# The down projection as 2x2 block products of seven over 14 of 22 inner chunks

### What is the reference?

```python
def swiglu(h, w_gate, w_up, w_down):
    return (jax.nn.silu(h @ w_gate) * (h @ w_up)) @ w_down
...
    for l in range(DEPTH):                                   # DEPTH = 2
        h = modulate(rms_norm(x, ffn1_norm_g[l]), sh1, sc1)
        x = x + 0.5 * g1[:, None, :] * swiglu(h, ffn1_w_gate[l], ffn1_w_up[l], ffn1_w_down[l])
        h = modulate(rms_norm(x, mix_norm_g[l]), sh2, sc2)
        x = x + g2[:, None, :] * token_mixing(h, ...)
        h = modulate(rms_norm(x, ffn2_norm_g[l]), sh3, sc3)
        x = x + 0.5 * g3[:, None, :] * swiglu(h, ffn2_w_gate[l], ffn2_w_up[l], ffn2_w_down[l])
```

### What does the change do?

In 15 of the 16 passes the down stage takes inner chunks 0 to 13 as seven pairs: with a pair of output chunks and the two token tiles they form 2x2 blocks, and seven products of seven matmuls each replace eight. Chunks 14 to 21 are multiplied as before (`rest`). The weight sums (`dsum`) and the sums of the activations (`dt1`, `dt2`) are made by VectorE; the latter lie in the space of the normed input. Copies between banks are ScalarE's (`da`), seed adds VectorE's (`d6`, `dc`). Weights of the down projection come as 14 and 8 chunks in place of 11 and 11. The conditioning matmuls (`mod`) that stood in the down stage move to the gate and up stage. The weight sums of the next pass (`wsum` 0 and 1) stand ahead of the steps `dd` and `de`. The last pass keeps the plain down stage.

```diff
+    def wdq(self, v, i, h):
+        _, p, pr, dp = v
+        return self.sb(self.w("wd", p, pr, 0, 2 * dp + i, 0) + h * NPR * 256, BF16, NPR * 128)
+    def dsum(self, i):
+        return self.sb(oWS[2] + i * NPR * 256, BF16, NPR * 128)
...
+        if fc + 1 == NFC and not last:
+            yield "dsum", v(0)
         if fc + 1 < NFC and (fc > 0 or (p, pr) == ((0, 0, 0), 0)):
...
+        if not last:
+            if fc % 2 == 1 and 3 <= fc <= 2 * NPR + 1:
+                yield "dt1", p, pr, fc // 2 - 1
+            if fc + 2 == NFC:
+                yield "dt2", p, pr, 0
+            if fc + 1 == NFC:
+                yield "dt2", p, pr, 1
     assert not jobs
+    if not last:
+        yield "da", v(0)
+        yield "fc", q(NFC - 1)
+        yield "d2", v(0)
+        yield "fd", q(NFC - 1)
+        yield "dt2", p, pr, 2
+        yield "dp", v(0), nn, NPL, NPL + 4
+        yield "d6", v(0)
+        yield "dp", v(0), nn, NPL + 4, NFC
+        yield from done(0, 0)
+        yield "dt2", p, pr, 3
+        for dp in range(KP):
+            if dp > 0:
+                yield "da", v(dp)
+                yield "d2", v(dp)
+                yield from some(djobs, 1)
+                yield "d6", v(dp)
+                yield "dp", v(dp), nn, NPL, NFC
+                yield from done(2 * dp, 0)
+                yield from some(djobs, 2)
+            yield "dc", v(dp), nn
+            yield from done(2 * dp, 1)
+            if dp == 0:
+                yield from some(djobs, 1)
+            if dp + 1 < KP:
+                yield "dsum", v(dp + 1)
+            elif after:
+                yield "wsum", (after[0], after[1], 0)
+            yield "dd", v(dp), nn
+            yield from done(2 * dp + 1, 0)
+            if dp + 1 < KP:
+                yield from some(djobs, 2)
+            elif after:
+                yield "fa", (after[0], after[1], 0)
+                yield "wsum", (after[0], after[1], 1)
+            else:
+                yield "sa", nn, 2 * pr, DC - 1
+            yield "de", v(dp), nn
+            yield from done(2 * dp + 1, 1)
+            if dp < 2:
+                yield from some(djobs, 2)
+            if dp == 2:
+                yield from some(djobs, len(djobs))
+                if after:
+                    yield "hs", after[0], after[2], after[1]
+        if not after:
+            yield "d3", p[:2]
+            yield "st", nn, 2 * pr
+        yield "sa", nn, 2 * pr + 1, DC - 1
+        return
...
-    if 0 in dat:
-        yield from mod()
...
-    for dc in range(1, DC):
-        if dc in dat:
-            yield from mod()
+    for dc in range(1, 5):
         for ti in range(2):
-            if after and (dc, ti) == (DC - 1, 1):
-                yield "fa", (after[0], after[1], 0)
             yield from down(dc, ti, 0, NFC)
-            if after and (dc, ti) == (DC - 1, 0):
-                yield "wsum", (after[0], after[1], 0)
             yield from some(djobs, 2)
-            if not after and (dc, ti) == (DC - 1, 0):
-                yield "sa", nn, 2 * pr, dc
-        if dc == 5:
-            assert not djobs
-            if after:
-                yield "hs", after[0], after[2], after[1]
-            else:
-                yield "d3", p[:2]
-    if after:
-        yield "wsum", (after[0], after[1], 1)
...
-    yield "wsum", (after[0], after[1], 1)
+            if (t, dcn) == (3, 5):
+                yield "wsum", (after[0], after[1], 1)
...
+    def seven(self, ps, w, src, fresh):
+        for i in range(NPR):
+            w_i = w[:, i * 128:(i + 1) * 128]
+            if fresh:
+                x = self.pe.matmul(ps, lhsT=w_i, rhs=src(i), start=i == 0, stop=i == NPR - 1)
+            else:
+                x = self.onto(ps, w_i, src(i), i == NPR - 1)
+        return x
...
+    def rest(self, name, v, i, ti, j0, j1):
+        pe, k = self.pe, self.k
+        _, p, pr, dp = v
+        pe.wait_ge(*k.on("w", "wd", p, pr, 1, 2 * dp + i, 0))
+        if dp == 0:
+            pe.wait_ge(*k.on("a", (p, pr, j1 - 1), ti))
+        w = k.wd(p, pr, 1, 2 * dp + i)
+        for j in range(j0, j1):
+            x = self.onto(k.bank(name, v), w[:, j - NPL, :], k.abuf(j, ti), j == NFC - 1)
+        return x
...
+    def da(self, v):
+        pe, k = self.pe, self.k
+        _, p, pr, dp = v
+        pe.wait_ge(*k.on("w", "wd", p, pr, 0, 2 * dp, 0))
+        if dp == 0:
+            pe.wait_ge(*k.on("dt1", p, pr, NPR - 1))
+        self.room("e", v)
+        self.seven(k.bank("e", v), k.wdq(v, 0, 0), lambda i: k.abuf(2 * i, 0), True).then_inc(*self.tile("e1", v))
+        pe.wait_ge(*k.on("ds1", v))
+        self.room("f", v)
+        self.seven(k.bank("f", v), k.dsum(0), lambda i: k.abuf(2 * i, 1), True).then_inc(*self.tile("f5", v))
+    def d2(self, v):
+        pe, k = self.pe, self.k
+        _, p, pr, dp = v
+        pe.wait_ge(*k.on("seed", v))
+        self.seven(k.bank("e", v), k.wdq(v, 0, 1), lambda i: k.abuf(2 * i + 1, 0), False).then_inc(
+            *k.inc("pe_tile", ("mm", "e2", v), ("free", "w", "wd", p, pr, 0, 2 * dp, 0)))
+    def d6(self, v):
+        pe, k = self.pe, self.k
+        _, p, pr, dp = v
+        pe.wait_ge(*k.on("seed", v))
+        pe.wait_ge(*k.on("ds2", v))
+        if dp == 0:
+            pe.wait_ge(*k.on("dt2", p, pr, 1, 0))
+        self.seven(k.bank("k", v), k.dsum(1), lambda i: k.tmat(pr, 0, i), False).then_inc(*self.tile("k6", v))
+    def dp(self, v, nn, j0, j1):
+        x = self.rest("e", v, 0, 0, j0, j1)
+        if j1 == NFC:
+            x.then_inc(*self.tile("c11", v))
+    def dc(self, v, nn):
+        pe, k = self.pe, self.k
+        _, p, pr, dp = v
+        pe.wait_ge(*k.on("fadd", v))
+        if dp == 0:
+            pe.wait_ge(*k.on("dt2", p, pr, 2, 0))
+        self.seven(k.bank("k", v), k.wdq(v, 1, 0), lambda i: k.tmat(pr, 1, i), False).then_inc(*self.tile("k7", v))
+        pe.wait_ge(*k.on("ds4", v))
+        self.seven(k.bank("f", v), k.dsum(2), lambda i: k.abuf(2 * i + 1, 1), False).then_inc(*self.tile("f3", v))
+        self.rest("f", v, 0, 1, NPL, NFC).then_inc(*k.inc("pe_tile", ("mm", "c12", v), ("free", "w", "wd", p, pr, 1, 2 * dp, 0)))
+    def dd(self, v, nn):
+        pe, k = self.pe, self.k
+        _, p, pr, dp = v
+        pe.wait_ge(*k.on("c22", v))
+        if dp == 0:
+            pe.wait_ge(*k.on("dt2", p, pr, 3, 0))
+        self.seven(k.bank("k", v), k.wdq(v, 1, 1), lambda i: k.tmat(pr, 2, i), False).then_inc(
+            *k.inc("pe_tile", ("mm", "k4", v), ("free", "w", "wd", p, pr, 0, 2 * dp + 1, 0)))
+        self.rest("k", v, 1, 0, NPL, NFC).then_inc(*self.tile("c21", v))
+    def de(self, v, nn):
+        k = self.k
+        _, p, pr, dp = v
+        self.rest("e", v, 1, 1, NPL, NFC).then_inc(*k.inc("pe_tile", ("mm", "c22", v), ("free", "w", "wd", p, pr, 1, 2 * dp + 1, 0)))
...
+    def da(self, v):
+        act, k = self.act, self.k
+        self.room("ps", "k", v)
+        act.wait_ge(*k.on("mm", "e1", v))
+        act.activation(out=k.bank("k", v), in_=k.bank("e", v), func=AF.Copy).then_inc(*k.inc("act_seed", ("seed", v)))
+        self.room("tmp", "s5", v)
+        act.wait_ge(*k.on("mm", "f5", v))
+        act.activation(out=k.tmp("s5", v), in_=k.bank("f", v), func=AF.Copy).then_inc(*k.inc("act_s5", ("s5", v)))
...
+        above = pass_above(q[0], pr)
+        if above and fc < 3:
+            dve.wait_ge(*k.on("mm", ("k7", "k7", "f3")[fc], ("d",) + above + (KP - 1,)))
...
+    def dt1(self, p, pr, i):
+        dve, k = self.dve, self.k
+        dve.wait_ge(*k.on("a", (p, pr, 2 * i), 0))
+        dve.wait_ge(*k.on("a", (p, pr, 2 * i), 1))
+        b11, b12 = k.abuf(2 * i, 0), k.abuf(2 * i, 1)
+        dve.tensor_tensor(out=b12, in0=b12, in1=b11, op=ALU.subtract).then_inc(*k.inc("dve_dt", ("dt1", p, pr, i)))
+    def dt2(self, p, pr, g):
+        dve, k = self.dve, self.k
+        def t2(i, n):
+            dve.wait_ge(*k.on("dt1", p, pr, i + n - 1))
+            dve.tensor_tensor(out=k.tsum(pr, 0, i, n), in0=k.apair(i, n, 1, 1), in1=k.apair(i, n, 0, 1), op=ALU.subtract).then_inc(
+                *k.inc("dve_dt", ("t2", p, pr, i)))
+        def t3(i, n, of):
+            dve.wait_ge(*k.on("t2", p, pr, of))
+            return dve.tensor_tensor(out=k.tsum(pr, 1, i, n), in0=k.tsum(pr, 0, i, n), in1=k.apair(i, n, 0, 0), op=ALU.subtract)
+        def t4(i, n, of):
+            dve.wait_ge(*k.on("t2", p, pr, of))
+            return dve.tensor_tensor(out=k.tsum(pr, 2, i, n), in0=k.apair(i, n, 1, 0), in1=k.tsum(pr, 0, i, n), op=ALU.subtract)
+        if g == 0:
+            dve.wait_ge(*k.on("mm", "f3", (p, pr, NFC - 3)))
+            t2(5, 2)
+            t3(5, 1, 5)
+        elif g == 1:
+            dve.wait_ge(*k.on("mm", "f5", (p, pr, NFC - 1)))
+            t2(0, 4)
+            t2(4, 1)
+            t3(0, 3, 0).then_inc(*k.inc("dve_dt", ("dt2", p, pr, 1, 0)))
+            dve.wait_ge(*k.on("mm", "e2", (p, pr, NFC - 1)))
+            t4(0, 3, 0)
+        elif g == 2:
```

(138 more changed lines are left out.)

71 lines of the change are left out of this document (47 added, 24 removed).

### What does the profiler show before the change?

How to read it: one execution, slowest core, us unless ns; L and a number is a source line. 1 busy time by engine, 2 the same in 40 slices (tenths; PEclk the granted TensorE clock), 3 DMA queues, 4 the chain that set the end, 5 groups by cost and what they waited for, 6 DMA issues and landing times.

```text
span 5588.2 us, 87900 instructions; the slowest of 8 cores (5577.5 to 5588.2 us)
## 1 busy us (share of the span) xinstructions
PE 5381.8 (96%) x26549; PEld 2474.6 (44%) x27066; DVE 3485.1 (62%) x6220; ACT 2193.8 (39%) x3499; POOL 680.1 (12%) x1082
## 2 busy tenths in 40 slices
PE   5999999999999999999999999999999999999998
PEld 2444444444444444444444444444444444444443
DVE  5565657755656565675675656677556555667665
ACT  4333433433333343343443334344333333434433
POOL 0111301010110130000000012000000002100000
PEclk8999999999999999999999999999999999999999
DMA  7654434355554443544664441234445444133456
GB/s 153 106 97 100 79 66 90 79 102 88 90 101 81 101 73 67 106 72 83 131 145 80 81 94 34 55 80 73 83 80 85 82 79 90 31 59 76 80 89 129
DMA packets 167056, 484.74 MB, mean 87 GB/s; under 512 B 16592, under 2 KB 16848, under 8 KB 166608
## 3 DMA queue, kind: packets, MB, share of 16 engines
q0 software_dynamic: 131040, 410.12, 42.4%
q1 hardware_dynamic: 35568, 68.99, 3.7%
HBM read 847.16 MB, written 33.55 MB: 158 GB/s over the span
## 4 chain that ended last, share of the span: by engine, by line
PE 89%; DVE 4%; issue 3%; DMA 1%; ACT 1%; SPq 0%; DVEq 0%; another core or an unknown queue 0%; ACTq 0%; POOL 0%; POOLq 0%
PE ps L943 33%; PE ps L1017 21%; PE ps L1190 6%; PE ps L963 5%; PE ps L955 5%; PE ps L1049 4%; PE ps L1264 3%; PE ps L1063 3%; PE ps L1121 2%; PE ps L1208 2%; PE ps L1200 1%; PE ps L1083 1%; DMA arena<-wmodt 1%; PE ps L1036 1%; DVE arena L1822 1%
## 5 line engine op out<-in xcount | busy, mean ns | idle before, releaser
L943 PE MATMUL ps<-arena 128*128 128x512 bf16 x8792 | 2036.7, 379 | 33.6 <-DVE ps L1679 16.3
L943 PEld LDWEIGHTS ps<-arena 128*128 128x128 bf16 x8960 | 875.1, 98 | 1091.7 <-issue 43.8
L1017 PE MATMUL ps<-arena 128*128 128x512 bf16 x5517 | 1223.9, 379 | 8.9 <-DMA arena<-wd 2.5
L1017 PEld LDWEIGHTS ps<-arena 128*128 128x128 bf16 x5632 | 550.1, 98 | 665.4 <-issue 5.3
L1343 ACT ACTIVATE arena<-arena 128x512 f32<-128x512 f32 x448 | 279.7, 627 | 931.2 <-DVE arena L1589 618.7
L1708 DVE SCALAR_TENSOR_TENSOR arena<-ps,arena 128x512 f32<-128x512 f32 x256 | 192.2, 751 | 620.9 <-PE ps L1017 611.8
L1685 DVE TENSOR_TENSOR ps<-ps,arena 128x512 f32<-128x512 f32 x352 | 246.2, 699 | 475.5 <-PE ps L943 467.0
L1467 ACT ACTIVATE arena<-ps,arena 128x512 f32<-128x512 f32 x384 | 253.7, 686 | 521.3 <-PE ps L943 518.5
L2049 POOL DMA_DIRECT2D arena<-wgu x352 | 186.1, 530 | 2098.0 <-PE ps L943 1727.4
L1370 ACT ACTIVATE ps<-ps 128x512 f32<-128x512 f32 x352 | 204.9, 582 | 570.5 <-PE ps L955 536.5
L1190 PE MATMUL ps<-arena 128*128 128x512 bf16 x1642 | 404.8, 380 | 1.1
(11 more groups left out here) (141 smaller groups left out, 5601.5 us busy)
## 6 DMA issues: line engine op xcount, KB each, us to landing
arena<-wgu POOLq DMA_DIRECT2D x352, 512.0 KB, 6.1
arena<-wd POOLq DMA_DIRECT2D x262, 352.0 KB, 5.0
arena<-wmodt POOLq DMA_DIRECT2D x80, 512.0 KB, 6.5
arena<-wmg POOLq DMA_DIRECT2D x64, 384.0 KB, 6.0
arena<-xT SPq DMA_DIRECT2D x64, 256.0 KB, 13.1
xs<-arena SPq DMA_DIRECT2D x16, 1024.0 KB, 4.5
arena<-xs SPq DMA_DIRECT2D x16, 1024.0 KB, 18.7
outT<-arena SPq DMA_DIRECT2D x16, 1024.0 KB, 8.0
```

Source lines behind the costliest of these rows:

```text
L943: return self.pe.matmul(out, lhsT=lhsT, rhs=rhs, start=False, stop=last, skip_group_check=True)
L1017: x = pe.matmul(ps, lhsT=k.wd(p, pr, g, dc, again)[:, j % GF, :], rhs=k.abuf(j, ti), start=j == 0, stop=j == NFC - 1)
```

### How fast was the old version?

| | before |
|---|---|
| time, median of 3 | 5853.81 us (5592.21 to 6099.47) |
| profiled execution | 5589.75 us, span 5588.2 us |
| TensorE busy | 5381.8 us (96%) |
| VectorE busy | 3485.1 us (62%) |
| ScalarE busy | 2193.8 us (39%) |
| GpSimd busy | 680.1 us (12%) |
| chain that ended last: TensorE, VectorE | 89%, 4% |
| of it the down matmuls, L1017 | 21% |
| mean granted clock, cores | 0.993 to 0.998 |

### Did it help?

Slower: a run takes 0.65% more time than it did.

The changed kernel is slower by a little: the ratio of its time to that of the kernel before is 1.0065, with a 95% interval of 1.005 to 1.008. The times are 5625 to 5632 us against 5592 to 5594 us. The medians of all executions, 5807.58 and 5723.88 us, hold disturbed ones, which the ratio leaves out.

What follows compares the result with a forecast made beforehand. The prediction took TensorE to be the bound where the change acts. About 125 us saved less some 95 us lost put the kernel about 30 us below 5590 us, at 5560 us, between 5490 and 5625.

Steps and rivals of the forecast that it cites:

- 28 matmuls fewer a pass: Down stage, 15 of 16 passes: four pairs a pass spare 28 matmuls, 420 in all, 91 us, all on the path.
- The waits at the pass border: TensorE's waits once a pass for weight sums and the seed add behind them, 18.0 + 16.3 us: most goes.
- Three seed waits a pass: Down stage's inner borders: TensorE waits for ScalarE's copy of the first product, 7 us a pass, about 100 us.
- some slack: Down stage: whatever slack VectorE finds lessens the about 100 us of new waits; no size given.
- The activation sums: Head of a pass: these sums add under 1 us each pass, 10 us in all.
- Weight loads stay early enough: Loads of weights: claimed to stay early enough, with no time charged for them.
- The other side: Down stage's first pair: VectorE falls behind there too, 13 us wait each pass, about 5660 us; no chance of its own given.

### Why was the prediction wrong?

The prediction was 5560 us, 30 us below before, in a range up to 5625. The kernel took 5625 to 5632 us, ratio 1.0065: just above the range, and slower where faster was forecast.

**The main cause of the outcome** is that the down stage gave its gain back to waits of TensorE on the order of work in ScalarE and VectorE. In the changed kernel's down stage the products need a seed copy by ScalarE, which stands behind squares and normalisation steps. 45 such waits took 81.8 us. When a reordering let the seed copy go first and split the next pass's input sums, with all work kept, the down stages fell from 1315 to 1239 us, and the kernel to 0.9924 of the time before. The second cause is that the conditioning steps (small matmuls, each with a 512 KB block of weights to load) left the down stage: with eight of them in the first gate and up stage, where four had been, it took 160.6 us for 130.8, and with four again 135.4.

Point by point:

- *28 matmuls fewer a pass are worth 91 us.* Borne out, by the work and by a sum: 420 matmuls fewer ran. With the two reorderings (seed copy ahead, input sums split) the 16 down stages were together 83 us shorter than before, 13 of them because four more matmuls of each changed down stage stood ahead of its start, so 70 us. The waits in these stages make 76 us of the 91: 18 us less for weight sums, 18 us more at the pass border, some 9 for seeds and 6 for the statistics of the norm.
- *The waits at the pass border, 34 us, mostly go.* Right for one of the two. The wait for the weight sums went from 18.0 us to nothing; the one for the seed add stayed, 13.1 us for 16.3. That makes 21 us, a term 13 us too large.
- *Three seed waits a pass, about 2, 3.5 and 1.5 us, 100 us in all, less some slack.* Right in place and cause. They were 1.6, 2.6 and 1.3 us, 81.8 us. The slack had no working behind it; with the activation sums the forecast took 95 us for both. Part of the smaller size is the weight sum, which takes 0.62 us and not up to 0.73.
- *The activation sums cost under 1 us a pass.* They cost less: no wait for them shows, and the seed add that follows them is waited for 0.2 us a pass, 3 us in all.
- *Weight loads stay early enough.* This step failed. For the down weights it holds: TensorE waited 2.4 us for them in all, 2.5 before. But the conditioning steps moved from the down stage to the gate and up stages, eight into the first, and no term of the sum had them. A conditioning block takes a slot of the ring of five and 512 KB of transfer. VectorE waited 12.8 us for gate and up blocks (4.1 before), TensorE 40.2 us for conditioning blocks (22.4 before), and the first stage went from 130.8 to 160.6 us. Of these 30 us some 3 only changed their stage (four matmuls of the down stage, 0.9 us, and the four conditioning steps, which were 1.6 us of the down stage before). When four of the eight went to the second pass, 25 us went with them.
- *No term for the clock.* This step failed too. Beside the 2.6 us wait TensorE's granted clock fell to its lower level, 1.2 GHz, for 3.4 us, in 12 of 15 down stages on the slowest core and in 8 to 11 on the others. At about 1.6 us each that is 19 us. The first gate and up stage, at 0.95 of full over 161 us, lost up to 8 us more to it, within its 30. In the reordered kernel with the split sums the same stages ran at a granted clock of 1.00.
- *The other side: VectorE falls behind in the first pair too, and each pass waits 13 us.* This didn't come. The seed waits of a pass were 5.5 us, and none stood in the first pair of output chunks; the kernel crossed to the slower side by the terms named above.

The sum by what was measured: 91 and 21 us saved; 82 us of seed waits, about 19 of clock, 3 at the seed add behind the activation sums, 27 in the first gate and up stage, and 8 more of waits for the statistics' input (17.7 to 25.4 us) lost. That is 27 us slower where 30 us faster were forecast: 13 us too much at the border, 54 us in three terms that the forecast did not have (27, 19 and 8), and 10 us the other way at the seeds. Measured were about 36 us; the rest, some 9 us, wasn't traced to one place. That VectorE's order and not its amount of work was at fault is shown only as far as the reorderings went: 1.6 us came back at the border in each of 11 passes, as a wait for ScalarE.

Whether the conditioning steps could have stayed in the down stage is open, and wasn't tried on the chip. By the code, with four weight blocks for each pair of output chunks and a conditioning block as the fifth, each block needs the slot of a block that is still in use, in a ring of five.

### What carries over to other kernels?

A product scheme that saves matmuls puts copies and adds on a chain between them: price each by what stands in front of it in its engine's order, and place the first products of the next block ahead of the last plain ones of this block. Look also at what the change pushes out of the way; here the moved side work cost a third of what the saved matmuls were worth. When a wait goes, ask which step is next in line: the first reordering gave 46 us, and the next 29 lay behind a block of sums in front of a seed add.

### What did the runs show of the hardware?

In the changed kernel, beside 12 of the 15 waits of 2.6 us between dense matmuls on core 1 the granted clock fell to its lower level for 3.4 us; beside the 15 waits of 1.5 to 1.9 us ahead of them in the same stages, and the 15 of 1.3 us behind them, it never fell. With the drop a pause costs about 1.6 us more than the wait itself says.

In the kernels before and after all eight cores ran dense matmuls at a mean granted clock of 0.988 to 0.998, and the 5632 down matmuls of before took 1223.9 us, 0.217 us each. The Trainium skill, "TensorE: Matmul & The Clock Gate", Part 1, tells to budget 1.95 GHz for such all-core work; in these executions the clock was 2.4 GHz but for the drops, and the measurement decides. A third value of the granted clock, 0.81, is in the traces of the two last kernels alone (input sums in two parts, with 8 and 4 and with 6 and 6 conditioning steps), in 28 stretches of 4 to 5 us on four of the cores; what brought it isn't shown. One of them, core 4 of the first of the two:

```profile
2703.00:2707.00 4.00, 3.91 (x16) 0.81 1.00 253
```
